# Applying the level masks of a blocked triangular inverse on VectorE, at the eviction of the product, instead of on GpSimd, on the matrix

## The chip, the cores and the metric

The kernel runs on one core of one Trainium2 chip. The metric is device microseconds of one execution. The runs of the kernel before took 2085.66, 2087.73 and 2091.40 us; the median is 2087.73 us.

## What is computed

The reference is one inference step of a two-layer decoder over a prompt of 256 tokens and 8 sampled sequences of 4 tokens. Layer 0 has a mixer of two head groups (attention with forgetting, and RWKV-7 time mixing, 8 heads of 64 each) and a dense feed-forward block; layer 1 has a pooling mixer and a mixture of 8 experts. The change lies in the prompt's RWKV-7 time mixing. Per head it is a recurrence of a 64 x 64 state over the tokens:

```python
def step(S, inp):
    r_t, w_t, k_t, v_t, kk_t, a_t = inp
    sa = jnp.einsum('bhvk,bhk->bhv', S, -kk_t)
    S = S * w_t[:, :, None, :] + sa[..., None] * (kk_t * a_t)[:, :, None, :] + v_t[..., None] * k_t[:, :, None, :]
    return S, jnp.einsum('bhvk,bhk->bhv', S, r_t)
```

The kernel computes it by chunks of 64 tokens. Inside a chunk the dependence of each `sa` on the earlier ones is a strictly triangular 64 x 64 matrix A per head, and the chunk needs the inverse of I - A.

## The kernel before, in words

One program drives five engines, each with its own instruction list; semaphores order them. Every engine works its list strictly in the order in which the program has it, and VectorE's helper `do` also waits for each instruction to end before the next.

The 256 prompt tokens are four chunks (n = 0 to 3), done in two pairs. For a pair, TensorE first makes the products of both chunks (`products`, L1250): a bank for each parity of heads, which VectorE masks into the tile `gt` (L1978), and two transposes, which ScalarE copies out. `gt[n % 2]` holds for each of 8 heads 64 columns of A and 64 columns of a second matrix; the heads of even and odd number sit in the two halves of the 128 partitions.

`invert` (L1265) then builds the inverse of I - A in LEVELS = 6 levels: at level lv, blocks of size 2^lv along the diagonal are already inverted, and pairs of them are joined into blocks of twice the size. The running inverse is kept as `tb` and, transposed, as `tt`. Each level needs the part of A that couples the two blocks of a pair, and the constant `levels` (L93) holds 6 masks of 64 x 64 that select it. A level, for both chunks of the pair:

- GpSimd multiplies A (from `gt`) by the level's mask into the tile `nm`, two instructions a chunk, one for each half of the partitions (`level`, L2192; the multiplication is L2197). Before it overwrites `nm` it waits until the product of the level before has read it.
- TensorE multiplies `nm` by the running inverse `tb` (at level 0 by the identity) into a bank, 8 products of 64 x 64, one for each head (L1278). ScalarE copies the bank into the tile `xb` (L1646).
- TensorE multiplies `xb` with `tt` in both orders into two banks (L1289 and L1294; at the last level only the second).
- VectorE adds the banks to `tb` (L1993) and `tt` (L1995): four adds of 128 x 256 a level for the pair, two at the last. At level 0 it adds the identity to `xb` and to `nm` instead (L1988, L1989).

TensorE's matmuls go through a helper and all stand at line 1004; its order is both chunks' first product, then both chunks' update products.

After each level VectorE works off three operations of another job (`some(3)`, L1996): the recurrence of the 8 sampled sequences, 4 steps of 8 operations on 128 x 2048 elements (L1956 to L1963, 32 in all). They start when the sample vectors have come back through memory by DMA (`svec_loaded`). The sixth operation of each step, L1961, needs a product of values and keys that GpSimd makes (`value_key`, L2200, multiplication L2206, 128 x 2048). There is one tile for it, so the product of step t waits until L1961 of the step before has read the tile (`vk_used`). GpSimd makes these four products after levels 1 and 4 of the first pair and levels 1 and 3 of the second (`after_level`, L2210). Behind the level-0 masks it also copies A into the tile `lu` (L2219).

Behind the inverse comes `advance` (L1297) for one chunk after the other, each step feeding the next: TensorE makes u, ScalarE copies it, TensorE makes sa out of the finished inverse `tt`, ScalarE copies it, TensorE makes the change of the state and the chunk's outputs y. VectorE adds the change to the state (L2004) and scales it (L2008). TensorE starts the next pair's products after both chunks of the pair.

The time mixing ends in a normalization whose result gives `mix_ready`; SP starts the weight loads of what follows only then (L2334).

Of the kernel before, what the change touches and what calls it, by code (L numbers as in the profile page):

```python
# [20 lines left out]
ALU = mybir.AluOpType  # L21
# [12 lines left out]
HC = HW // P  # L34
# [14 lines left out]
L = 64  # L49
# [22 lines left out]
def constants():  # L72
# [4 lines left out]
    def put(name, a):  # L77
        at, n = CONST[name]
        c[:a.shape[0], at:at + n] = a.reshape(a.shape[0], n)
# [12 lines left out]
    put("eyes", (s == t) * 1.0)  # L92
    put("levels", np.concatenate([((s // (2 * m) == t // (2 * m)) & (s // m % 2 == 0) & (t // m % 2 == 1)) * 1.0  # L93
                                  for m in (1 << i for i in range(LEVELS))], 1))
# [152 lines left out]
def kth(n, lv):  # L247

    return 2 * LEVELS * (n // 2) + 2 * lv + n % 2
# [29 lines left out]
def build_program(nc, a, y_p, y_s, k_p, k_s, v_p, v_s, lf_p, lf_s, st_p, st_s, sh_p, sh_s, pool_p, pool_s):  # L279

    ctx = ExitStack()
    with ctx:
# [719 lines left out]
        def _(pe):  # L1002
# [262 lines left out]
            def invert(pair):  # L1265

                for lv in range(LEVELS):
                    for i in range(2):
                        n = 2 * pair + i
                        k = LEVELS * n + lv  # L1270
                        pe.wait_ge(s("nm_ready"), kth(n, lv) + 1)
                        if lv:
                            pe.wait_ge(s("t_ready"), t_count(n, lv - 1))
                        b = banks.open(pe, f"x_{k}", (s("xb_ready"), kth(n, lv) + 1))
                        for h in range(H):
                            c, o = h // 2, own(h % 2)
                            rhs = K("eyes")[o] if lv == 0 else tb[o, i, c, :]
                            last = mm(b[o, L * c:L * (c + 1)], nm[o, i, c, :], rhs, True, True)  # L1278
                        last.then_inc(s("x_mm"), 1)
# [201 lines left out]
        def _(act):  # L1481
# [151 lines left out]
            for pair in range(NCH // 2):  # L1633
                for n in (2 * pair, 2 * pair + 1):
# [4 lines left out]
                    for a_ in range(2):  # L1639
                        o = own(1 - a_)  # L1640
                        for dst in (sav, su):
                            copy(of(dst[o, n % 2], a_), of(vt[o], a_), s("vt_ready") if a_ and dst is su else chain)
                for lv in range(LEVELS):
                    for n in (2 * pair, 2 * pair + 1):
                        act.wait_ge(s("x_mm"), kth(n, lv) + 1)
                        copy(xb[:, n % 2].rearrange("p h k -> p (h k)"), banks[f"x_{LEVELS * n + lv}"][:, 0:HC * L], s("xb_ready"))  # L1646
                    if pair + lv == 0:

                        for a_ in range(2):
                            for c in range(HC):  # L1650
                                copy(lu[own(a_), :, 2 * c + a_, :], ar[own(a_), c, :, 0, :], s("lu_own"))
                for n in (2 * pair, 2 * pair + 1):
# [73 lines left out]
        def _(dve):  # L1726
# [247 lines left out]
            for pair in range(NCH // 2):  # L1974
# [6 lines left out]
                for lv in range(LEVELS):  # L1981
                    for n in (2 * pair, 2 * pair + 1):
                        i = n % 2
                        if lv == 0:
                            dve.wait_ge(s("x_mm"), kth(n, lv) + 1)
                            dve.wait_ge(s("xb_ready"), kth(n, lv) + 1)
                            idb = spread(K("eyes"), 1, HC)
                            do(TT(tb[:, i], xb[:, i], idb, ALU.add), s("t_ready"))  # L1988
                            do(TT(tt[:, i], nm[:, i], idb, ALU.add), s("t_ready"))  # L1989
                            continue  # L1990
                        if lv < LEVELS - 1:
                            dve.wait_ge(s("t_mm"), t_mms(n, lv) - 1)
                            do(TT(fh(tb[:, i]), fh(tb[:, i]), banks[f"t_{n}{lv}"][:, 0:HC * L], ALU.add), s("t_ready"))  # L1993
                        dve.wait_ge(s("t_mm"), t_mms(n, lv))
                        do(TT(fh(tt[:, i]), fh(tt[:, i]), banks[f"tt_{n}{lv}"][:, 0:HC * L], ALU.add), s("t_ready"))  # L1995
                    some(3)  # L1996
# [130 lines left out]
        def _(pool):  # L2127
# [63 lines left out]

            def level(n, lv):  # L2192

                for a_ in range(2):
                    o = own(a_)
                    mask = spread(K("levels")[o, L * lv:L * (lv + 1)], 1, HC)
                    me.step(pool.tensor_tensor(nm[o, n % 2], of(gt[o, n % 2], a_)[:, :, 0:L], mask, ALU.mult),  # L2197
                            s("nm_ready") if a_ else s("pool_chain"))
# [10 lines left out]

            after_level = {(0, 1): 0, (0, 4): 1, (1, 1): 2, (1, 3): 3}  # L2210
            for pair in range(NCH // 2):
                both = (2 * pair, 2 * pair + 1)
                for n in both:
                    pool.wait_ge(s("gt_ready"), 2 * n + 2)
                    level(n, 0)
                for n in both:
                    for a_ in range(2):
                        o = own(1 - a_)
                        me.step(pool.tensor_copy(of(lu[o, n], a_), of(gt[o, n % 2], a_)[:, :, 0:L]),  # L2219
                                s("lu_ready") if a_ else s("pool_chain"))  # L2220
                for lv in range(1, LEVELS):
                    for n in both:
                        pool.wait_ge(s("x_mm"), kth(n, lv - 1) + 1)
                        if lv == 1:
                            pool.wait_ge(s("t_ready"), t_count(n, 0))
                        level(n, lv)
                    if (pair, lv) in after_level:
                        value_key(after_level[pair, lv])
            pool.wait_ge(*once("fst_copied"))
# [148 lines left out]
```

## Time and profile before

| | us |
|---|---|
| median of three runs | 2087.73 |
| the profiled execution | 2089.39 |
| its span, first to last instruction | 2087.5 |
| TensorE busy | 1784.7 (85%) |
| VectorE busy | 413.1 (20%) |
| ScalarE busy | 249.6 (12%) |
| GpSimd busy | 192.6 (9%) |

The mean granted clock of TensorE is 0.898 of full speed over the span. The tables of the page average over stages of different kinds: the stage of the change, some 165 us from about 345 us on, is 8% of the span, and there VectorE and GpSimd are the busy engines. The profile calls the engines PE (matmuls), PEld (TensorE's weight loads), DVE (VectorE), ACT (ScalarE), POOL (GpSimd) and SP. Tiles that lie in a common buffer have that buffer's name there: `gt`, `nm`, `xb` and `lu` are "ring", `tb` and the value-key tile "other", `tt` is "wide", the banks of PSUM are "bank", and the masks "const".

### The profile page before, as it was taken

Reading aid. Unit: us, or ns where it says so; the run is one execution under the profiler, and the core shown is the slowest. Engines: PE = TensorE matmul, PEld = TensorE weight load, DVE = VectorE, ACT = ScalarE, POOL = GpSimd, SP = SyncE. Lnnn points to the kernel's source line nnn. Section 1 sums busy time; section 2 is a strip of 40 time slices with the busy share of each in tenths; the row PEclk is TensorE's granted clock in tenths of the full one; section 3 lists DMA queues with packets and bytes.
Section 4 is the critical chain, followed back from the end, with each engine's and each line's share of the span. In section 5 each row is a group of like instructions: output and inputs, shape, how many; then the busy total and the mean of one; then the engine's idle time right before and its main releaser. Section 6 shows DMA issues by size and latency. Waiting matters only on the chain.

```text
span 2087.5 us, 25877 instructions
## 1 busy us (share of the span) xinstructions
PE 1784.7 (85%) x10676; PEld 1305.8 (63%) x10677; DVE 413.1 (20%) x726; ACT 249.6 (12%) x491; POOL 192.6 (9%) x207
## 2 busy tenths in 40 slices
PE   6997696557799999789769999789999799997784
PEld 3765354455577777564349999339995389953331
DVE  2013524964211111562000000000001000010002
ACT  2121243011200000231000001010001000010101
POOL 4003502662000000030000000000000000000001
PEclk8998586565899999989979999999999999999897
DMA  9751042000735555704985555999779997889995
GB/s 340 270 199 62 24 122 53 3 1 26 271 131 202 202 182 197 256 12 150 390 311 212 211 200 195 354 391 357 275 268 338 390 389 256 289 313 389 392 391 214
DMA packets 235292, 481.61 MB, mean 231 GB/s; under 512 B 16575, under 2 KB 90691, under 8 KB 234803
## 3 DMA queue, kind: packets, MB, share of 16 engines
q1 hardware_dynamic: 229755, 471.91, 62.5%
q0 software_dynamic: 3904, 5.44, 0.8%
q10 hardware_dynamic: 1568, 3.34, 0.4%
q8 instruction: 47, 0.77, 0.2%
q14 instruction: 18, 0.15, 0.0%
HBM read 473.12 MB, written 7.90 MB: 230 GB/s over the span
## 4 chain that ended last, share of the span: by engine, by line
PE 69%; DMA 16%; DVE 5%; POOL 4%; issue 3%; SPq 2%; ACT 2%; POOLq 0%; ACTq 0%; DVEq 0%
PE bank L1004 67%; DMA ring<-in_moe_w_up 14%; POOL ring L2197 2%; DMA ring<-in_ada_w 1%; POOL other L2206 1%; ACT ring L1486 1%; SPq L2319 1%; SPq L2284 0%; DVE ring L1870 0%; DVE ring L1861 0%; DVE wide L1778 0%; DVE wide L1762 0%; SPq L836 0%; PE bank L1137 0%; DVE wide L2087 0%
## 5 line engine op out<-in xcount | busy, mean ns | idle before, releaser
L1004 PE MATMUL bank<-wide,ring 128*128 128x144 f32 (+4 forms) x4240 | 696.9, 332 | 27.9 <-issue 15.6
L1004 PEld LDWEIGHTS bank<-wide,ring 128*128 128x128 f32 (+2 forms) x4240 | 618.4, 191 | 106.1 <-issue 40.2
L1004 PE MATMUL bank<-ring,wide 128*64 128x384 f32 (+2 forms) x1600 | 295.0, 525 | 89.7 <-DMA ring<-in_moe_w_up 75.4
L1004 PE MATMUL bank<-other,ring 128*128 128x144 f32 (+3 forms) x2016 | 290.8, 317 | 48.9 <-POOL ring L2197 28.6
L1004 PEld LDWEIGHTS bank<-other,ring 128*128 128x128 f32 (+1 forms) x2016 | 266.4, 191 | 73.9 <-POOL ring L2197 30.2
L1004 PEld LDWEIGHTS bank<-ring,wide 128*64 128x64 f32 (+1 forms) x1600 | 122.8, 158 | 250.5 <-issue 231.9
L1004 PE MATMUL bank<-ring,other 128*64 128x512 f32 x560 | 128.0, 596 | 8.4 <-ACT other L729 8.4
L795 DVE TENSOR_TENSOR other<-other,bank 128x288 f32<-128x288 f32 (+3 forms) x48 | 21.4, 446 | 500.5 <-PE bank L1004 500.5
L777 DVE TENSOR_TENSOR other<-other,bank 64x512 f32<-64x512 f32 (+1 forms) x40 | 24.5, 612 | 458.5 <-ACT other L726 458.5
L2263 POOL TENSOR_TENSOR small<-const 128x1 f32<-128x1 f32 x1 | 0.2, 193 | 1136.3 <-DMA expert_rows<-other 1136.3
L1004 PE MATMUL bank<-ring 128*64 128x64 f32 (+6 forms) x468 | 77.7, 398 | 13.4 <-ACT ring L1486 8.8
L1004 PEld LDWEIGHTS bank<-ring,other 128*64 128x64 f32 x560 | 38.4, 137 | 75.4 <-issue 64.2
L751 ACT ACTIVATE other<-bank 128x288 f32<-128x288 f32 (+3 forms) x48 | 19.4, 404 | 498.5 <-PE bank L1004 498.5
L1004 PEld LDWEIGHTS bank<-ring 128*64 128x64 f32 (+4 forms) x468 | 48.0, 202 | 39.8 <-ACT ring L1486 13.5
L2197 POOL TENSOR_TENSOR ring<-ring,const 64x256 f32<-64x256 f32 x48 | 65.6, 1367 | 54.9 <-DVE ring L1978 46.7
L1004 PEld LDWEIGHTS bank<-const,other 64*128 64x128 f32 (+2 forms) x408 | 49.3, 182 | 32.3 <-issue 28.2
L1486 ACT ACTIVATE ring<-bank 128x512 f32<-128x512 f32 (+8 forms) x110 | 45.4, 437 | 176.4 <-PE bank L1004 113.8
L1004 PE MATMUL bank<-const,other 64*128 64x64 f32 (+2 forms) x408 | 59.0, 281 | 0.0
L726 ACT ACTIVATE other<-bank 64x512 f32<-64x512 f32 (+1 forms) x40 | 21.6, 541 | 308.5 <-PE bank L1004 308.5
L1004 PE MATMUL bank<-ring,silucT 128*32 128x512 f32 x384 | 48.0, 631 | 6.0 <-DMA ring<-in_ada_w 6.0
L1486 ACT ACTIVATE other<-bank 128x512 f32<-128x512 f32 (+4 forms) x48 | 24.4, 525 | 170.2 <-PE bank L1004 147.9
L1004 PE MATMUL bank<-wide,const 128*128 128x288 f32 (+1 forms) x100 | 37.1, 515 | 7.7 <-ACT wide L1667 3.2
(331 smaller groups left out, 998.1 us busy)
## 6 DMA issues: line engine op xcount, KB each, us to landing
ring<-in_moe_w_gate SPq DMA_DIRECT2D x32, 2048.0 KB, 13.0
ring<-in_moe_w_up SPq DMA_DIRECT2D x32, 2048.0 KB, 16.7
ring<-in_moe_w_down SPq DMA_DIRECT2D x32, 2048.0 KB, 16.8
ring<-in_ada_w SPq DMA_DIRECT2D x24, 2048.0 KB, 14.0
ring<-in_moe_w_gate SPq DMA_DIRECT2D x32, 1536.0 KB, 12.5
ring<-in_moe_w_up SPq DMA_DIRECT2D x32, 1536.0 KB, 16.3
ring<-in_moe_w_down SPq DMA_DIRECT2D x32, 1536.0 KB, 16.4
ring<-in_w_in SPq DMA_DIRECT2D x5, 2048.0 KB, 12.5
```

What stands on the lines that cost most here:

```text
L726: act.activation(sg[0:HALF, part, 0:P * n], B[part][HALF:P, 0:P * n], ACT.Silu).then_inc(s("moe_silu"), 2)
L751: act.activation(sg[:, p % 2, 0:w], B[2 * (p % 2)][:, 0:w], ACT.Silu).then_inc(s("moe_silu"), 1)
L777: dve.tensor_tensor(ea[0:HALF, part, 0:P * n], sg[0:HALF, part, 0:P * n], B[part][0:HALF, 0:P * n], ALU.mult)\
L795: dve.tensor_tensor(eaT[:, 2 * p:2 * p + n, 0:k], sg[:, p % 2, 0:n * k].rearrange("p (c q) -> p c q", c=n), B[2 * (p % 2) + 1][:, 0:n * k] ...
L1004: return pe.matmul(out, lhsT, rhs, start=start, stop=stop, skip_group_check=True)
L1486: me.give(act.activation(out, in_, ACT.Copy), sem)
L2197: me.step(pool.tensor_tensor(nm[o, n % 2], of(gt[o, n % 2], a_)[:, :, 0:L], mask, ALU.mult), s("nm_ready") if a_ else s("pool_chain"))
L2206: me.step(pool.tensor_tensor(vk, spread(sval[:, t, :], 2, DH), spread(svec[:, t, 3, :], 1, 32), ALU.mult), s("vk_ready"))
L2263: me.step(pool.tensor_tensor(small[:, 50:51], ident[:, 0:1], ident[:, 0:1], ALU.add), s("pool_chain"))
L2319: sp.dma_start(svec[2 * H * q + f:2 * H * (q + 1):2].rearrange("p t i k -> p (t i) k"), scratch[q].rearrange("t i h k -> h (t i) k")).then ...
```

## The change

From level 1 on the product is made with all of A, straight out of `gt`, and the mask is applied to the product: VectorE multiplies the bank by the mask as it writes `xb`. The mask is therefore given for the product's rows and columns instead of A's (transposed for all levels but the first). At level 0 GpSimd still masks A into `nm`, and VectorE copies the product. ScalarE no longer copies into `xb`; its eight copies into `lu` (L1651) now come ahead of the first pair's inverse. TensorE no longer waits for `nm` beyond level 0. VectorE takes each level's two masked evictions ahead of that level's adds. GpSimd's list for a pair becomes: level-0 masks, `lu` copies, two `value_key` products.

```diff
--- before.py
+++ after.py
@@ -90,7 +90,8 @@
     put("chunk", np.where(t < L, s < t, s <= t - L) * 1.0)
     s, t = p % L, np.arange(L)[None, :]
     put("eyes", (s == t) * 1.0)
-    put("levels", np.concatenate([((s // (2 * m) == t // (2 * m)) & (s // m % 2 == 0) & (t // m % 2 == 1)) * 1.0
+    put("levels", np.concatenate([((s // (2 * m) == t // (2 * m)) & ((s if m == 1 else t) // m % 2 == 0)
+                                   & ((t if m == 1 else s) // m % 2 == 1)) * 1.0
                                   for m in (1 << i for i in range(LEVELS))], 1))
     put("fold", (p % 32 == np.arange(9)[None, :]) * 1.0)
     put("heads", (np.arange(H)[:, None] == np.arange(32)[None, :] // NT) * 1.0)
@@ -1268,14 +1269,16 @@
                     for i in range(2):
                         n = 2 * pair + i
                         k = LEVELS * n + lv
-                        pe.wait_ge(s("nm_ready"), kth(n, lv) + 1)
                         if lv:
                             pe.wait_ge(s("t_ready"), t_count(n, lv - 1))
+                        else:
+                            pe.wait_ge(s("nm_ready"), n + 1)
                         b = banks.open(pe, f"x_{k}", (s("xb_ready"), kth(n, lv) + 1))
                         for h in range(H):
                             c, o = h // 2, own(h % 2)
                             rhs = K("eyes")[o] if lv == 0 else tb[o, i, c, :]
-                            last = mm(b[o, L * c:L * (c + 1)], nm[o, i, c, :], rhs, True, True)
+                            lhs = nm[o, i, c, :] if lv == 0 else gt[o, i, h, 0:L]
+                            last = mm(b[o, L * c:L * (c + 1)], lhs, rhs, True, True)
                         last.then_inc(s("x_mm"), 1)
                     for i in range(2):
                         n = 2 * pair + i
@@ -1640,15 +1643,11 @@
                         o = own(1 - a_)
                         for dst in (sav, su):
                             copy(of(dst[o, n % 2], a_), of(vt[o], a_), s("vt_ready") if a_ and dst is su else chain)
-                for lv in range(LEVELS):
-                    for n in (2 * pair, 2 * pair + 1):
-                        act.wait_ge(s("x_mm"), kth(n, lv) + 1)
-                        copy(xb[:, n % 2].rearrange("p h k -> p (h k)"), banks[f"x_{LEVELS * n + lv}"][:, 0:HC * L], s("xb_ready"))
-                    if pair + lv == 0:
-
-                        for a_ in range(2):
-                            for c in range(HC):
-                                copy(lu[own(a_), :, 2 * c + a_, :], ar[own(a_), c, :, 0, :], s("lu_own"))
+                if pair == 0:
+
+                    for a_ in range(2):
+                        for c in range(HC):
+                            copy(lu[own(a_), :, 2 * c + a_, :], ar[own(a_), c, :, 0, :], s("lu_own"))
                 for n in (2 * pair, 2 * pair + 1):
                     act.wait_ge(s("u_mm"), n + 1)
                     copy(ub[:, n % 2].rearrange("p h k -> p (h k)"), banks[f"u{n}"][:, 0:HC * DH], s("u_ready"))
@@ -1980,10 +1979,15 @@
                               spread(K("chunk"), 1, HC), ALU.mult), s("gt_ready"))
                 for lv in range(LEVELS):
                     for n in (2 * pair, 2 * pair + 1):
+                        dve.wait_ge(s("x_mm"), kth(n, lv) + 1)
+                        x = banks[f"x_{LEVELS * n + lv}"][:, 0:HC * L].rearrange("p (c t) -> p c t", c=HC)
+                        if lv == 0:
+                            do(dve.tensor_copy(xb[:, n % 2], x), s("xb_ready"))
+                        else:
+                            do(TT(xb[:, n % 2], x, spread(K("levels")[:, L * lv:L * (lv + 1)], 1, HC), ALU.mult), s("xb_ready"))
+                    for n in (2 * pair, 2 * pair + 1):
                         i = n % 2
                         if lv == 0:
-                            dve.wait_ge(s("x_mm"), kth(n, lv) + 1)
-                            dve.wait_ge(s("xb_ready"), kth(n, lv) + 1)
                             idb = spread(K("eyes"), 1, HC)
                             do(TT(tb[:, i], xb[:, i], idb, ALU.add), s("t_ready"))
                             do(TT(tt[:, i], nm[:, i], idb, ALU.add), s("t_ready"))
@@ -2189,11 +2193,11 @@
                 me.step(pool.tensor_copy(zv[own(a_), :, :, 1 - a_, :], by_chunk(rp[:, PV:PV + HC, :])[own(a_)]),
                         once.give("zv_ready") if a_ else s("pool_chain"))
 
-            def level(n, lv):
+            def level(n):
 
                 for a_ in range(2):
                     o = own(a_)
-                    mask = spread(K("levels")[o, L * lv:L * (lv + 1)], 1, HC)
+                    mask = spread(K("levels")[o, 0:L], 1, HC)
                     me.step(pool.tensor_tensor(nm[o, n % 2], of(gt[o, n % 2], a_)[:, :, 0:L], mask, ALU.mult),
                             s("nm_ready") if a_ else s("pool_chain"))
 
@@ -2207,25 +2211,18 @@
                         s("vk_ready"))
 
 
-            after_level = {(0, 1): 0, (0, 4): 1, (1, 1): 2, (1, 3): 3}
             for pair in range(NCH // 2):
                 both = (2 * pair, 2 * pair + 1)
                 for n in both:
                     pool.wait_ge(s("gt_ready"), 2 * n + 2)
-                    level(n, 0)
+                    level(n)
                 for n in both:
                     for a_ in range(2):
                         o = own(1 - a_)
                         me.step(pool.tensor_copy(of(lu[o, n], a_), of(gt[o, n % 2], a_)[:, :, 0:L]),
                                 s("lu_ready") if a_ else s("pool_chain"))
-                for lv in range(1, LEVELS):
-                    for n in both:
-                        pool.wait_ge(s("x_mm"), kth(n, lv - 1) + 1)
-                        if lv == 1:
-                            pool.wait_ge(s("t_ready"), t_count(n, 0))
-                        level(n, lv)
-                    if (pair, lv) in after_level:
-                        value_key(after_level[pair, lv])
+                for t in range(2):
+                    value_key(2 * pair + t)
             pool.wait_ge(*once("fst_copied"))
             store(st_p[0, 0].rearrange("(c a) v k -> (a v) c k", a=2), bkt[:, 0, 0:HC, :])
             pool.wait_ge(s("sy_ready"), NT)
```

## Rows read from the trace of the kernel before

**Rows 1.** The chain of waits over the whole span: shares by line

```profile
by line: PE bank L1004 67.0%; DMA ring<-in_moe_w_up 14.2%; issue 2.7%; POOL ring L2197 2.5%; DMA ring<-in_ada_w 1.1%; POOL other L2206 0.9%; ACT ring L1486 0.6%; SPq L2319 0.5%; SPq L2284 0.5%; DVE ring L1870 0.4%; DVE ring L1861 0.4%; DVE 
```

**Rows 2.** The same chain in order of time, first pair: start, us, what

```profile
395.52 3.15 issue
398.67 4.81 PE bank L1004 x80
```

**Rows 3.** Timeline, VectorE, first pair: start, us, instruction [idle before, releaser]

```profile
361.29 2.29 DVE L1956 TENSOR_TENSOR ring<-ring 128x2048 f32<-128x2048 f32 x1 [2.59 <-DMA ring<-sample_operands]
...
369.24 0.42 DVE L1993 TENSOR_TENSOR other<-other,bank 128x256 f32<-128x256 f32 x1
...
404.17 2.29 DVE L1962 TENSOR_TENSOR ring<-ring 128x2048 f32<-128x2048 f32 x1
406.49 0.88 DVE L1995 TENSOR_TENSOR wide<-wide,bank 128x256 f32<-128x256 f32 x2
```

**Rows 4.** Stretch, length, busy us (x count) of PE, PEld, DVE, ACT, POOL; PEclk; DMA share, GB/s

```profile
361.30:407.40 46.10, 24.12 (x454) 23.00 (x454) 44.97 (x33) 3.84 (x10) 36.37 (x18) 0.61 0.10 34
438.87:489.50 50.63, 23.77 (x475) 22.71 (x477) 44.23 (x32) 4.23 (x11) 38.66 (x22) 0.66 0.01 2
```

**Rows 5.** Timeline, VectorE, second pair

```profile
438.87 2.70 DVE L1958 TENSOR_TENSOR ring<-ring 128x2048 f32<-128x2048 f32 x1
...
449.75 0.42 DVE L1993 TENSOR_TENSOR other<-other,bank 128x256 f32<-128x256 f32 x1 [2.72 <-PE bank L1004]
...
452.32 0.42 DVE L1995 TENSOR_TENSOR wide<-wide,bank 128x256 f32<-128x256 f32 x1 [0.43 <-PE bank L1004]
...
463.42 3.99 DVE L1956 TENSOR_TENSOR ring<-ring 128x2048 f32<-128x2048 f32 x1
...
488.64 0.87 DVE L1995 TENSOR_TENSOR wide<-wide,bank 128x256 f32<-128x256 f32 x2
```

**Rows 6.** Groups of VectorE from 345 to 512: x count, busy us, mean ns

```profile
L1993 DVE TENSOR_TENSOR other<-other,bank 128x256 f32<-128x256 f32 x16 | 6.7, 421 | 4.4 <-PE bank L1004 4.0
L1978 DVE TENSOR_TENSOR ring<-bank,const 128x512 f32<-128x512 f32 x8 | 5.5, 692 | 14.5 <-PE bank L1004 14.4
```

**Rows 7.** TensorE's update products of two levels, then stretches as in rows 4 (clock before last two)

```profile
448.57 1.06 PE L1004 MATMUL bank<-ring,wide 64*64 64x64 f32 x16
...
463.98 0.66 PE L1004 MATMUL bank<-ring,wide 64*64 64x64 f32 x16
464.44 0.66 PE L1004 MATMUL bank<-wide,ring 64*64 64x64 f32 x16
...
448.50:452.70 4.20, 3.70 (x70) 3.51 (x66) 1.65 (x4) 0.38 (x1) 4.04 (x3) 0.54 0.03 6
...
463.90:466.50 2.60, 2.14 (x74) 2.00 (x69) 2.60 (x1) 0.38 (x1) 2.52 (x2) 1.00 0.00 0
```

**Rows 8.** Timeline, TensorE and ScalarE: level 5 and the recurrence of each pair's first chunk

```profile
400.45 1.95 PE L1004 MATMUL bank<-wide,ring 64*64 64x64 f32 x32
402.33 1.12 PE L1004 MATMUL bank<-ring 128*64 128x64 f32 x16
...
403.50 0.38 ACT L1486 ACTIVATE ring<-bank 128x256 f32<-128x256 f32 x1 [2.38 <-PE bank L1004]
...
407.01 1.12 PE L1004 MATMUL bank<-ring,wide 64*64 64x64 f32 x16 [3.56 <-issue]
409.00 8.43 PE L1004 MATMUL bank<-ring 128*64 128x64 f32 x64 [0.87 <-ACT ring L1486]
...
490.71 8.43 PE L1004 MATMUL bank<-ring 128*64 128x64 f32 x64 [0.87 <-ACT ring L1486]
```

**Rows 9.** GpSimd: its masks (ns min/median/max), then its timeline in the second pair

```profile
L2197 POOL TENSOR_TENSOR ring<-ring,const x48: 715/724/2688, 348.8 to 482.8; 64x256 f32<-64x256 f32 x48
...
436.54 2.02 POOL L2219 COPY ring<-ring 64x256 f32<-64x256 f32 x4
...
461.65 3.62 POOL L2206 TENSOR_TENSOR other<-ring 128x2048 f32<-128x2048 f32 x1
```

## The prediction

> **What bounds the kernel now.** The change touches one stage, the blocked inverse with the recurrence behind it: about 345 to 510 us of the span. I read the chain of waits first. It puts GpSimd's mask line at 2.5% of the span, 52 us, the largest item outside the matmuls and weight loads [rows 1]. Taken at its word, GpSimd paces the inverse, and a change that takes 40 of its 48 masks away must pay. The same chain in order of time has an unexplained 3.15 us of "issue" ahead of the last level's products [rows 2], a hint that something else ended last.
>
> So I read VectorE's timeline for the first pair of chunks [rows 3]. After the sample vectors land, at 361.29, it never pauses: the level-5 adds at 406.49, for one, start 0.03 us after the sample operation that ends at 406.46. By window it is busy 44.97 us of 46.10, with 33 instructions [rows 4]; gaps of 0.03 us between them make the rest. Its last wait, 2.59 us, was on the DMA ahead of this stretch. VectorE, not GpSimd, sets the first pair. Its load is 15 sample operations of 2.29 us or more and 18 adds of 0.42 us.
>
> The second pair is mixed: 44.23 us busy in 50.63 [rows 4]. At level 1 VectorE waits for products that GpSimd's masks held up, with adds at 449.75 to 452.32, spaced by the matmuls, and later levels run back to back again [rows 5].
>
> **The change, part by part.** Everything off VectorE's chain costs nothing here: ScalarE loses 24 copies and does its eight block copies a little earlier, well before the products that need them; GpSimd loses 40 masks; the product reads its weights from another tile of the same shape. No DMA is added or moved. The value-key multiplications move ahead of other GpSimd work: the second waits for an operation of VectorE's level 1, with nothing urgent queued behind it; the third I cost below; the fourth, last in the loop, waits for a level-1 operation of the second pair.
>
> *One level, 1 to 4.* Before, a level's four adds take 1.82 us (0.42 and a 0.03 gap each), because ScalarE's copy and TensorE's update products run while VectorE does its sample operations. Now the mask stands behind the sample operations in VectorE's queue, and the update products behind the mask, so they run while VectorE waits. The mask of 128x256 from PSUM has no row. Its bounds are 0.42 us (adds of that size with one PSUM operand) and 0.69 us (the masked eviction of twice the size) [rows 6]; I take 0.42, the same element count. Then: gap and mask 0.45; 0.10 to the first matmul; TensorE start to first add 1.18 (448.57 to 449.75); three pitches to the fourth add, 2.57 (449.75 to 452.32); the add, 0.45. Sum 4.75 us, against 1.82: **+2.93 a level** [rows 5, 7]. The second chunk's mask lies under the first one's matmuls. That is at TensorE's lower level, 1.2 GHz: 0.86 us a group. At 2.4 GHz the pitch is 0.47 and the sum 3.2 us. Those fast groups came straight behind a busy stretch, and after a pause the granted clock was 0.54 again [rows 7]. After the change each level's update products come first after some 6 us of idle TensorE, so I take the lower level.
>
> *First pair.* Its level-0 sample operations start at 361.29 in both, set by the DMA; the two level-0 copies that VectorE takes over (at most 0.45 us each) fit into the 2.59 us that it waited there [rows 3]. Four levels: +11.7. The 12 sample operations of levels 1 to 4 took 37.2 us (369.24 to 406.46) less 16 adds, 29.9 us; without GpSimd's masks beside them I price them at 2.32 with the gap, 27.8: **-2.1**. *Level 5 and the recurrence:* before, 10.94 us from the first add (406.49) to the end of the chunk's output products (409.00 and 8.43). Products, the u step and its copy were over while VectorE was busy. Now: 0.55 to the first matmul, 1.88 for both update groups, 1.55 for u and its copy, 0.04, then 10.42 from the start of the sa step: 14.44 us [rows 8]. **+3.5.** The three sample operations after level 5 lie under the output products, as now. First pair: +13.1.
>
> *Second pair.* The third value-key multiplication, before behind level-1 masks, now follows GpSimd's copies that end at 438.56 [rows 9], just as VectorE reaches its last level-0 adds. These two don't run side by side: with the 3.62 us multiplication from 461.65 on GpSimd, VectorE's operation from 463.42 took 3.99 us, that is 2.29 after the other's end at 465.27 [rows 5, 9]. So I let it hold VectorE to 442.3 and put about 1 us of adds behind: sample operations from 443.3 instead of 438.87, **+4.4**. Level 0's copies are inside that. Then 14 sample operations at 2.32 and four levels at 4.75 give 51.5 us, where 438.87 to 488.64 took 49.8: **+1.7**, since 10 us of waits and collisions disappear with GpSimd's masks. The tail: 14.44 against 10.50 (488.64 to 490.71 and 8.43): **+3.9** [rows 5, 8]. Second pair: +10.0.
>
> The Trainium skill (SBUF — State Buffer, Who interferes with whom) says that a VectorE instruction with two SBUF inputs and a GpSimd one that reads SBUF exclude each other for a whole instruction, and one with a single SBUF input does not collide. By it, too, the masks from PSUM would go unhindered and the third multiplication would hold VectorE back; without it the sum would be about 3.6 us less.
>
> Sum: 13.1 + 10.0 = **+23.1 us**. Nothing absorbs it: the weight loads behind the stage wait for the stage's result in SP's queue (L2334). Against the profiled execution, 2089.39 (span 2087.5), this gives 2112.5. The shown median is 1.66 lower; on that footing I forecast **2111 us**.
>
> **Rivals.** *GpSimd really is the pace* (2052 us). If the sample operations had room to spare, the masks' 52 us on the chain would fall away but for the eight level-0 ones (8 x 0.72 = 5.8) and VectorE would add 24 masks and copies (24 x 0.45 = 10.8): -35.6. For it: the chain [rows 1]. Against it: VectorE without a gap through the first pair [rows 3, 4]. It decides only if VectorE's sample operations can slip behind the adds of the next level, and the queue is in order. The Trainium skill (GPSIMD Engine Reference, 4.1 Engine selection) advises VectorE for elementwise products, where GpSimd is about twice as slow for two inputs. Here this holds instruction by instruction: a median of 0.724 us for half the partitions, up to 2.69, against 0.42 for all of them [rows 6, 9]. It would say faster; it doesn't speak of a queue that is already full. I give 4%.
>
> *TensorE stays at 2.4 GHz* (2095 us). Eight levels at 3.2 instead of 4.75 take back 12.4, the two tails 1.75 each (two groups, u and sa at the fast rows' length): +7.2. For it: it was granted 1.00 in parts of the second pair. Against: bursts of five us and pauses of six, and 1.2 GHz after the pauses [rows 7]. 19%.
>
> *The fast clock and no collision* (2091 us). If the third multiplication also slips under other work, another 3.6 goes: +3.6, inside the measurement. 9%.
>
> *Collisions reach the new masks* (2118 us). If masks from PSUM are held up as well, the second and fourth multiplication stop VectorE for 3.62 us each: +7.2. The adds from PSUM kept 0.42 beside GpSimd all along [rows 6], so 6%.
>
> **Numbers.** Forecast 62%, the rivals as above. Within 0.3%, 6.3 us, is about what a measurement of this kernel can't tell from no change. Faster by more: 4%, and 1% for what I don't see: 0.05. Same: 0.09 for the third rival, 0.10 with the edge of the second. Slower: 0.85. The range runs from the warm clock, 2094, to the collision case with a little for masks at 0.69 instead of 0.42 (up to 0.27 on each of ten levels' first masks): 2119.
>
> **What would show it.** VectorE's timeline should have, at each of levels 1 to 4, a mask pair of 0.42, a wait of about 0.8 us for TensorE, then four adds 0.86 apart; its sample operations should be 2.29 apart from a few; the chain should name VectorE and TensorE in place of L2197; the two output products should end some 13 and 23 us later than at 417.4 and 499.1. I am wrong if the level-5 adds of the first pair come at or before 406, if the adds are spaced by less than 0.5 us, or if the third value-key multiplication leaves the level-0 adds of the second pair alone.

## The result, and the profile after

| | before | after |
|---|---|---|
| median of four runs, us | 2087.0 | 2107.73 |
| lowest to highest | 2085.66 to 2091.4 | 2106.57 to 2111.64 |
| profiled execution, its span | 2089.39, 2087.5 | 2107.15, 2105.3 |
| GpSimd busy | 192.6 | 133.0 |
| ScalarE busy | 249.6 | 240.0 |
| VectorE busy | 413.1 | 418.4 |

The change makes the kernel slower, by 1.0%: ratio 1.01, 95% interval 1.0087 to 1.0113, 20.7 us between the medians. The forecast was 2111, its range 2094 to 2119. The busy times say the opposite of the result: GpSimd and ScalarE together lost 69 us of work, VectorE gained 5.

The page of the kernel after, parts 1 and 4 (busy time of each engine; shares of the chain of waits):

```profile
PE 1782.7 (85%) x10676; PEld 1304.6 (62%) x10677; DVE 418.4 (20%) x750; ACT 240.0 (11%) x467; POOL 133.0 (6%) x167
...
PE 69%; DMA 16%; DVE 9%; SPq 2%; issue 2%; ACT 2%; POOL 0%; DVEq 0%; POOLq 0%; ACTq 0%
```

GpSimd is gone from the chain, just as one would wish who had read it as the bound [rows 1]. The time went elsewhere, and VectorE's timeline of the kernel after has it. Here is a whole level of the first pair (start, us, instruction [idle before, releaser]); it answers to [rows 3]:

```profile
369.23 2.29 DVE L1958 TENSOR_TENSOR ring<-ring 128x2048 f32<-128x2048 f32 x1
371.56 2.29 DVE L1959 TENSOR_TENSOR ring<-ring 128x2048 f32<-128x2048 f32 x1
373.88 2.29 DVE L1960 TENSOR_TENSOR ring<-ring,other 128x2048 f32<-128x2048 f32 x1
376.21 0.88 DVE L1987 TENSOR_TENSOR ring<-bank,const 128x256 f32<-128x256 f32 x2
377.92 0.42 DVE L1997 TENSOR_TENSOR other<-other,bank 128x256 f32<-128x256 f32 x1 [0.83 <-PE bank L1005]
378.78 0.42 DVE L1999 TENSOR_TENSOR wide<-wide,bank 128x256 f32<-128x256 f32 x1 [0.43 <-PE bank L1005]
379.63 0.42 DVE L1997 TENSOR_TENSOR other<-other,bank 128x256 f32<-128x256 f32 x1 [0.43 <-PE bank L1005]
380.48 0.42 DVE L1999 TENSOR_TENSOR wide<-wide,bank 128x256 f32<-128x256 f32 x1 [0.43 <-PE bank L1005]
380.94 2.29 DVE L1961 TENSOR_TENSOR ring<-ring 128x2048 f32<-128x2048 f32 x1
...
387.91 0.88 DVE L1987 TENSOR_TENSOR ring<-bank,const 128x256 f32<-128x256 f32 x2
```

The masks (L1987) take 0.88 for two. Then VectorE stands before every one of the four adds, 0.83 and three times 0.43 us, because TensorE gets its input only with the masks. Mask to next sample operation is 380.94 - 376.21 = 4.73 us; with the three sample operations behind it the level takes 11.70 us, to the next masks at 387.91. TensorE's timeline of the same level:

```profile
376.69 1.12 PE L1005 MATMUL bank<-ring,wide 64*64 64x64 f32 x16 [6.75 <-DVE ring L1987]
377.60 1.06 PE L1005 MATMUL bank<-wide,ring 64*64 64x64 f32 x16
378.45 1.06 PE L1005 MATMUL bank<-ring,wide 64*64 64x64 f32 x16
379.30 1.06 PE L1005 MATMUL bank<-wide,ring 64*64 64x64 f32 x16
```

It idled 6.75 us, then worked at a pitch of 0.85 us, 1.2 GHz; the granted clock of this stretch is in the table below. Stretches of the kernel after by window, as in [rows 4]: levels 1 to 4 of the first pair; the level-0 sample operations and levels 1 to 4 of the second; and the products above:

```profile
364.62:411.32 46.70, 20.45 (x384) 19.55 (x384) 37.61 (x37) 0.00 (x0) 3.62 (x1) 0.65 0.00 1
453.01:504.46 51.45, 21.67 (x406) 20.64 (x402) 42.19 (x39) 0.00 (x0) 5.66 (x1) 0.63 0.00 1
376.20:381.00 4.80, 4.31 (x80) 4.31 (x82) 2.59 (x7) 0.00 (x0) 3.62 (x1) 0.50 0.00 0
```

In the first line VectorE is busy 37.61 of 46.70 us. The kernel before needed 37.25 us for the same levels:

```profile
369.24:406.49 37.25, 19.57 (x368) 18.61 (x368) 36.29 (x28) 3.46 (x9) 28.55 (x17) 0.64 0.01 1
```

Its VectorE was busy 36.29 us of them. So 1.3 of the 9.45 us more are work, and 8.1 are VectorE standing still. TensorE's products took as long as before (19.57 us for 368 of them, 20.45 for 384; mean granted clock 0.64 and 0.65): here the change did not slow them, it uncovered them. Over the stage, the groups of VectorE put the waits before the adds down to TensorE:

```profile
L1999 DVE TENSOR_TENSOR wide<-wide,bank 128x256 f32<-128x256 f32 x20 | 8.4, 421 | 9.3 <-PE bank L1005 9.3
L1997 DVE TENSOR_TENSOR other<-other,bank 128x256 f32<-128x256 f32 x16 | 6.7, 420 | 10.1 <-PE bank L1005 10.1
```

19.4 us of idle time stand ahead of these adds (last columns). Before it was 6.6: 4.4 ahead of L1993 [rows 6] and 2.2 ahead of L1995:

```profile
L1995 DVE TENSOR_TENSOR wide<-wide,bank 128x256 f32<-128x256 f32 x20 | 8.4, 421 | 2.2 <-PE bank L1004 1.6
```

The stage, from the first sample operation to the start of the last chunk's output products, went from 140.3 us (361.29 to 501.61) to 163.1 (356.66 to 519.80): **+22.8 us**. Its end before, then its start and end after:

```profile
501.61 7.58 PE L1004 MATMUL bank<-ring 128*64 128x64 f32 x48 [0.88 <-ACT ring L1486]
...
356.66 2.29 DVE L1955 TENSOR_TENSOR ring<-ring 128x2048 f32<-128x2048 f32 x1 [4.35 <-DMA ring<-sample_operands]
...
519.80 7.58 PE L1005 MATMUL bank<-ring 128*64 128x64 f32 x48 [0.88 <-ACT ring L1489]
```

The span shows only 17.8 of it because this execution reached the stage 4.6 us earlier. That is scatter ahead of the stage: 3.9 of the 4.6 us are there already at an instruction well ahead of the changed code (VectorE's L1914 at 315.34 before, the same one as L1913 at 311.43 after). In the ten profiles of this document that instruction comes anywhere from 310.27 to 315.54, and the kernels with GpSimd's masks (311.73, 313.71, 315.34) lie among the others.

### The profile page after: what moved, and what is told of

It is laid out like the page before. It is cut to its first block, busy times and chain, and to the rows that moved or that the text cites. A ratio compares the mean times of both kernels' runs of the same rounds, so it can differ in the third digit from the quotient of the medians.

```text
span 2105.3 us, 25837 instructions
## 1 busy us (share of the span) xinstructions
PE 1782.7 (85%) x10676; PEld 1304.6 (62%) x10677; DVE 418.4 (20%) x750; ACT 240.0 (11%) x467; POOL 133.0 (6%) x167
## 4 chain that ended last, share of the span: by engine, by line
PE 69%; DMA 16%; DVE 9%; SPq 2%; issue 2%; ACT 2%; POOL 0%; DVEq 0%; POOLq 0%; ACTq 0%
PE bank L1005 68%; DMA ring<-in_moe_w_up 14%; DMA ring<-in_ada_w 1%; SPq L2316 1%; ACT ring L1489 0%; DVE ring L1957 0%; SPq L2281 0%; DVE ring L1960 0%; DVE ring L1961 0%; DVE ring L1959 0%; DVE ring L1958 0%; DVE ring L1869 0%; DVE wide L1777 0%; DVE ring L1860 0%; DVE wide L1761 0%
## 5 line engine op out<-in xcount | busy, mean ns | idle before, releaser
L1005 PEld LDWEIGHTS bank<-ring,wide 128*64 128x64 f32 (+1 forms) x1600 | 122.1, 161 | 306.4 <-issue 235.2
L752 ACT ACTIVATE other<-bank 128x288 f32<-128x288 f32 (+3 forms) x48 | 19.4, 404 | 498.5 <-PE bank L1005 498.5
L1489 ACT ACTIVATE ring<-bank 128x512 f32<-128x512 f32 (+8 forms) x86 | 36.0, 452 | 206.3 <-PE bank L1005 145.5
L2052 DVE TENSOR_TENSOR other<-other,bank 128x288 f32<-128x288 f32 x22 | 10.0, 454 | 163.8 <-PE bank L1005 163.8
```

The source lines that it names most:

```text
L752: act.activation(sg[:, p % 2, 0:w], B[2 * (p % 2)][:, 0:w], ACT.Silu).then_inc(s("moe_silu"), 1)
L1005: return pe.matmul(out, lhsT, rhs, start=start, stop=stop, skip_group_check=True)
L1489: me.give(act.activation(out, in_, ACT.Copy), sem)
L2052: do(TT(ffact[:, i % 2, n % 4, :], ffsilu[:, n % 2, :], banks[f"up{n}"][:, 0:N], ALU.mult), s("act_ready"))
```

## Experiments

My theory, **A**: VectorE's list is full, and the change puts a request of TensorE's (the masks) directly ahead of the use of its answer (the adds), so the four groups of products between them, 3.7 us a level at the lower clock (376.69 to 380.36), run while VectorE waits: 2.1 us of idle time a level (0.83 and three times 0.43). Rivals: **B**, the masks are dearer or disturbed on VectorE; **C**, GpSimd's value-key products do the damage in their new places; **D**, the clock alone.

**One sample operation between request and answer.**

```diff
  # masked evictions of both chunks
+ some(1 if lv else 0)
  # adds of both chunks
- some(3)
+ some(2 if lv else 3)
```

> The changed kernel with one of each level's three sample operations moved from behind the adds to between the masked evictions and the adds (levels 1 to 5); the number of operations is the same. Theory (the loss is VectorE waiting for the update products that now stand behind its masks): the 2.3 us operation fills the wait, a level takes about 9.7 us instead of 11.7 (0.9 masks, 2.32, adds until 5.05, two operations), eight levels give back 16 us: about 2092 us, 1.002 of the kernel before, and the waits of 0.83 and 0.43 us ahead of the adds mostly disappear from VectorE's timeline. Rival (the loss is the masks' own time on VectorE and the handover to TensorE): the masks and handovers are all still there, no more than 2 us change, 2106 to 2108.

Measured: 2100.45 us, ratio to the kernel before 1.0061 (1.0045 to 1.0078); 7.3 us less than after. VectorE's timeline of this kernel:

```profile
377.28 4.96 DVE L1961 TENSOR_TENSOR ring<-ring 128x2048 f32<-128x2048 f32 x1
...
388.75 0.88 DVE L1987 TENSOR_TENSOR ring<-bank,const 128x256 f32<-128x256 f32 x2
389.66 2.29 DVE L1956 TENSOR_REDUCE ring<-ring 128x32 f32<-128x2048 f32 x1
391.98 0.42 DVE L1998 TENSOR_TENSOR other<-other,bank 128x256 f32<-128x256 f32 x1
...
398.45 0.88 DVE L1987 TENSOR_TENSOR ring<-bank,const 128x256 f32<-128x256 f32 x2
...
461.60 4.06 DVE L1961 TENSOR_TENSOR ring<-ring 128x2048 f32<-128x2048 f32 x1
```

The level is 9.70 us (388.75 to 398.45) where the kernel after has 11.70, as theory A priced it (about 9.7), and no add of it waits. The total fell short. The stage gave back 11.1 us of the 16 expected (358.70 to 510.71, 152.0 us); 4.4 of the rest are the two long rows of L1961, 4.96 and 4.06 instead of 2.29. The end of the sample operation before it, L1960, releases GpSimd's value-key product, and L1961 now begins while that product still runs (376.48 to 380.10 and 459.89 to 463.51 on GpSimd). So C holds for a part, in this order of the list. The total gave back 7.3 us, 3.8 less than the stage: 2.0 of it is that this execution reached the stage later (358.70 against 356.66), the rest has no explanation here.

**No sample operations in the list at all**, on both kernels: the recurrence of the samples comes behind the inverse of both pairs.

```diff
- some(3)
...
- # value_key products inside the pairs
+ for t in range(NT): value_key(t)      # behind both pairs
```

> The kernel before with all 32 sample operations and the four value-key products moved behind the recurrence, so that VectorE has only the adds between the levels. About 70 us of sample operations then stand alone behind the recurrence, so the total may be above 2087. Theory (the sample operations in VectorE's queue set the pace of the inverse, not GpSimd): a level falls from 9 to 10 us to about 4 to 5.5, set by TensorE and GpSimd. Rival (GpSimd sets the pace by itself): a level stays above 7 us. To be set against the same move on the changed kernel.

> The changed kernel with the same move: all sample operations and value-key products behind the recurrence. Theory (the change loses only because its masks and update products queue with the sample operations): without them the change costs nothing; a level takes 3.5 to 5.2 us, and the total is within 2 us of, or up to 8 us below, the kernel before with the same move. Rival (masks on VectorE are slower whatever else it does): the total is some 20 us above the kernel before with the same move.

Measured: 2102.23 us (2099.1 to 2106.47) for the masks on GpSimd, 2104.72 (2102.11 to 2107.11) for the masks on VectorE; their runs overlap. One line each of VectorE's timeline at two neighbouring levels, masks on GpSimd:

```profile
364.15 0.42 DVE L1993 TENSOR_TENSOR other<-other,bank 128x256 f32<-128x256 f32 x1 [1.36 <-PE bank L1004]
...
367.34 0.42 DVE L1993 TENSOR_TENSOR other<-other,bank 128x256 f32<-128x256 f32 x1 [1.37 <-PE bank L1004]
```

and masks on VectorE:

```profile
361.51 0.42 DVE L1987 TENSOR_TENSOR ring<-bank,const 128x256 f32<-128x256 f32 x1
...
364.66 0.43 DVE L1987 TENSOR_TENSOR ring<-bank,const 128x256 f32<-128x256 f32 x1
```

A level is 3.19 us in the first and 3.15 in the second, shorter than expected for either (4 to 5.5, 3.5 to 5.2); one level of the second, from 364.66, took 4.57. In the first GpSimd does set the pace (9.53 us for 12 masks without a pause, 0.79 each, four a level), and taking it away gains nothing, since the new loop through VectorE is as long. B falls: with nothing else in the list the masks cost no more on VectorE than on GpSimd. The 2.5 us between the medians, just over the 2 expected, are less than the 3.3 that one add lost (3.73 us at 402.67) to a value-key product which this edit puts into the second pair.

**The list spread, on both kernels.** From level 2 on (in the second pair from level 1) one sample operation stands between masks and adds; one stands behind the adds of each level, three behind the last, and the rest lie behind the state updates of the recurrence and ahead of an eviction of the second pair, where VectorE waited for TensorE. The third value-key product comes earlier. The same order of VectorE's list was put on the kernel before.

```diff
+ some(pair * (n % 2))                  # ahead of the evictions into gt
...
  # masked evictions of both chunks
+ some((0, pair, 1, 1, 1, 1)[lv])
  # adds of both chunks
- some(3)
+ some((pair, 1, 1, 1, 1, 3)[lv])
...
  # scale the chunk's state
+ some(3)
...
- for t in range(2): value_key(2 * pair + t)
+ for t in (range(3) if pair == 0 else range(3, 4)): value_key(t)
```

> The changed kernel with the sample operations spread: none at the first pair's level 0, two a level (one between masks and adds, one behind the adds), three behind level 5, three behind each state update, and the third value-key product made while the first pair's recurrence runs. Theory: a level takes about 7.4 us instead of 11.7, the wait for the sample vectors and the collision at the second pair's level 0 go, some 50 us less: about 2057 us, 0.986 of the kernel before. Rival (products and handovers set the level at above 9 us, or the operations behind the state updates delay the recurrence): 2075 or more.

> The kernel before (masks on GpSimd, ScalarE copies) with VectorE's sample operations spread just as in the run spread_after: two a level, the rest behind level 5 and the state updates; the value-key products after levels 1, 4 and 5 of the first pair and 3 of the second. Theory (GpSimd's masks set the pace as soon as VectorE is relieved, since each can be held up by a two-input sample operation): a level takes about 8 us against 7.4 in spread_after, the total 2073 to 2080, above spread_after's 2069.4. Rival (the change costs whatever the order of VectorE's list): the total is below spread_after's, 2066 or less.

Measured: 2069.4 us with the change, ratio 0.9909 (0.9892 to 0.9926), and 2071.21 without it, 0.9919 (0.9896 to 0.9941). By totals the two can't be told apart. In their profiles, from the start of GpSimd's first value-key product, which the landing of the sample vectors releases in both (359.08 and 359.74), to the last chunk's output products (481.14 and 486.54), it is 122.1 us with the change and 126.8 without; that is one execution of each. So the masks on VectorE, which cost 20.7 us in the old order, cost nothing or gain a few us in the new one, and what separates the kernels is the order of the list. Without the change the total came out below the 2073 to 2080 expected and above the rival's 2066: products that GpSimd's masks held up keep VectorE waiting at some levels only (2.01 us ahead of 370.64, 2.80 ahead of 396.15). With the change the total missed the 2057 expected by 12. The VectorE timeline with the change:

```profile
372.27 0.88 DVE L1988 TENSOR_TENSOR ring<-bank,const 128x256 f32<-128x256 f32 x2
373.19 2.29 DVE L1958 TENSOR_TENSOR ring<-ring 128x2048 f32<-128x2048 f32 x1
375.51 0.42 DVE L1999 TENSOR_TENSOR other<-other,bank 128x256 f32<-128x256 f32 x1
...
379.65 0.88 DVE L1988 TENSOR_TENSOR ring<-bank,const 128x256 f32<-128x256 f32 x2
...
384.72 4.06 DVE L1961 TENSOR_TENSOR ring<-ring 128x2048 f32<-128x2048 f32 x1
```

The level is 7.38, as worked out. What is missing are four long instructions like the last row: 4.92, 4.06 and 4.06 for sample operations, 3.56 for a pair of state updates of 0.87. Their excess is 2.63 + 1.77 + 1.77 + 2.69 = 8.9 us of the 12, all beside value-key products.

**The third value-key product in the first pair's list**, alone, on the kernel after (the last line of the diff above).

> The changed kernel with one edit: the third value-key product is made at the end of the first pair's list on GpSimd instead of after the second pair's copies. Theory (it is what held VectorE's level-0 add of the second pair for 3.72 us): that add falls to 0.42 to 0.50 us, the second pair starts its sample operations 3.3 us earlier, the total is 2104 to 2105. Rival (the long add has another cause, or the collision only moves): the add stays long or another operation of 128 x 2048 becomes about 3.6 us longer, the total stays at 2107 to 2108.

In the kernel after, the start of the second pair has the collision that the prediction put there, GpSimd's third product beside VectorE's level-0 adds:

```profile
448.10 3.68 POOL L2210 TENSOR_TENSOR other<-ring 128x2048 f32<-128x2048 f32 x1
...
448.33 3.72 DVE L1993 TENSOR_TENSOR wide<-ring,const 128x256 f32<-128x256 f32 x1
...
453.01 2.29 DVE L1957 TENSOR_TENSOR ring<-ring 128x2048 f32<-128x2048 f32 x1
```

With the product moved, the same add:

```profile
450.74 0.42 DVE L1993 TENSOR_TENSOR wide<-ring,const 128x256 f32<-128x256 f32 x1
...
452.11 2.29 DVE L1957 TENSOR_TENSOR ring<-ring 128x2048 f32<-128x2048 f32 x1
```

From the last eviction to the first sample operation it is 6.10 us (446.01 to 452.11) instead of 9.18 (443.83 to 453.01). The total doesn't show the 3.1 us: 2108.01 (2104.25 to 2108.16), no better than 2107.73. The stage is 2.0 us shorter; 1.1 went back where the second pair's output products took 8.43 us instead of 7.33, at a granted clock of 0.50 instead of 0.62. The term is shown in the trace, its worth in the total is not.

**TensorE kept busy.** Six idle products of 128x512 a level, into a bank of their own, behind the update products; nothing reads them.

```diff
+ if lv:
+     b = banks.open(pe, f"warm_{pair}{lv}", ...)
+     for _ in range(6): mm(b[:, :], ident, const[:, 0:512], True, True)
```

> The changed kernel with six idle products of 128 x 512 on TensorE in each level from 1 on, behind the level's two first products, into a spare bank that nobody reads: they keep TensorE busy while VectorE does its sample operations. Theory (the update products run at 1.2 GHz because TensorE pauses before them): the granted clock is 1.0 at most levels, the adds come 0.47 us apart instead of 0.86, a level takes 10.2 us instead of 11.7; up to 12 us less over eight levels and up to 3.5 at the two tails: 2092 to 2098. Rival (the spacing is not the clock's, or not on the path): 2107 or more, the more so where an idle product still runs as the masks end.

Measured: 2093.18 us (ratio 1.0025, 1.0014 to 1.0036), 14.5 less than after. TensorE's timeline of this kernel, a level as above:

```profile
386.20 0.68 PE L1005 MATMUL bank<-ring,wide 64*64 64x64 f32 x16 [1.86 <-DVE ring L1991]
386.71 0.63 PE L1005 MATMUL bank<-wide,ring 64*64 64x64 f32 x16
```

and VectorE's:

```profile
385.72 0.88 DVE L1991 TENSOR_TENSOR ring<-bank,const 128x256 f32<-128x256 f32 x2
387.00 0.42 DVE L2001 TENSOR_TENSOR other<-other,bank 128x256 f32<-128x256 f32 x1 [0.39 <-PE bank L1005]
387.46 0.42 DVE L2003 TENSOR_TENSOR wide<-wide,bank 128x256 f32<-128x256 f32 x1
...
395.82 0.88 DVE L1991 TENSOR_TENSOR ring<-bank,const 128x256 f32<-128x256 f32 x2
```

The groups are 0.47 us apart instead of 0.85, 2.4 GHz (granted clock 1.00 from 386.20 to 388.10), the adds likewise; the level is 10.10 against 11.70. This is the prediction's rival "TensorE stays at 2.4 GHz" made true, at 2093 where it said 2095. So at the full clock the kernel after loses 14.5 us less, as D has it; in the stage the profile shows 12.7 of it (355.61 to 506.08, 150.5 us), and that execution was the fastest of eight (2087.83). How much idle products would give the kernel before was not run. D alone doesn't hold. Over the levels of the first pair the mean clock is no lower after the change than before it (0.65 and 0.64 above), over those of the second hardly (0.63, before 0.66 [rows 4]). And with one sample operation between request and answer, a level with the same three sample operations is 9.70 us at 1.2 GHz (granted clock 0.50 from 389.20 to 393.00 in that kernel), less than the 10.10 at the full clock here.

**The collisions taken out of the spread kernel.** The value-key tile is given free one sample operation later (by L1961 instead of L1960, so that the next GpSimd product meets a mask from PSUM and the reduction), the first product waits for level 2, and two other operations of the list change places.

```diff
- do(TT(sst, sst, vk, ALU.add), s("vk_used"))
- do(TT(sprod, sst, rows(t, 4), ALU.mult))
+ do(TT(sst, sst, vk, ALU.add))
+ do(TT(sprod, sst, rows(t, 4), ALU.mult), s("vk_used"))
...
+ pool.wait_ge(s("xb_ready"), kth(0, 2) + 1)
```

> The run spread_after with its collisions avoided: the value-key products start behind the operation that follows their release (and the first behind the first pair's second mask level), so that they run beside masks, adds from PSUM and a reduction; two operations instead of three behind the second state update, and one moved behind the second pair's first evictions. Theory: the four lengthened operations of spread_after (4.92, 4.06, 3.56 and 4.06 us against 2.29, 2.29, 0.87 and 2.29) go back to their own length and the second pair's evictions come some 3 us earlier: 2058 to 2062. Rival (they lengthen for another cause): no more than 3 us less than spread_after's 2069.4.

Measured: **2059.78 us**, ratio to the kernel before 0.9868 (0.9851 to 0.9886), the fastest of all. VectorE's timeline:

```profile
376.90 0.88 DVE L1988 TENSOR_TENSOR ring<-bank,const 128x256 f32<-128x256 f32 x2
...
381.96 2.29 DVE L1961 TENSOR_TENSOR ring<-ring 128x2048 f32<-128x2048 f32 x1
384.28 0.88 DVE L1988 TENSOR_TENSOR ring<-bank,const 128x256 f32<-128x256 f32 x2
385.20 2.29 DVE L1962 TENSOR_REDUCE ring<-ring 128x32 f32<-128x2048 f32 x1
```

and GpSimd's product beside it:

```profile
384.39 3.62 POOL L2214 TENSOR_TENSOR other<-ring 128x2048 f32<-128x2048 f32 x1 [18.06 <-DVE ring L1961]
```

From 384.39 to 388.01 GpSimd multiplies, and neither the masks from PSUM nor the reduction is lengthened. No sample operation of this kernel is longer than 2.29 us. The 9.6 us from the spread kernel answer to the 8.9 us of excess counted there; the operations that changed places are in the 9.6 too, and no run separates them. The Trainium skill (SBUF — State Buffer, Who interferes with whom) has the rule: two SBUF inputs on VectorE exclude a GpSimd instruction that reads SBUF, one SBUF input or a `tensor_reduce` doesn't. All rows shown here agree: 3.72 for an add of two SBUF tiles, 0.42 for adds from PSUM, 2.29 for the reduction.

## Why the prediction was right

- **VectorE, not GpSimd, sets the first pair**: right. Removing GpSimd from the chain gained nothing, and the spread list gains 17 us without touching GpSimd's masks. Three readings on the way were off and move no term of the sum: issue, at 2.7%, is a larger item of the chain than L2197 [rows 1]; at level 2 of the second pair the adds were still spaced by the matmuls (460.52 to 462.97, waits of 0.32 to 0.43 us); and the operation at 463.42 ended 2.14 us after the product, not 2.29.
- **A level, +2.93 to 4.75**: right in every part, to 0.07 us. Masks at 0.42 (the lower bound, as chosen), 0.83 us wait, adds 0.85 to 0.86 apart; 4.73 measured. That TensorE would be at 1.2 GHz was the choice on which the sum stood; the idle products show that 14.5 us hung on it.
- **First pair, +13.1**: from the first sample operation to the end of its first output products, 56.14 us became 69.07, +12.9. Levels 1 to 4 gave +9.45 (forecast 11.7 - 2.1 = 9.6), the tail 14.41 (forecast 14.44).
- **Second pair, +10.0**: 81.71 became 91.60, +9.9, but two sizes were off, by +1.4 and -1.5, and that they cancelled is luck. *Start:* forecast +4.4, measured +5.8. The collision took its 3.3; on top of it the pair's own products ran at a lower clock (granted 0.53 from 438.73 to 447.40, against 0.86 from 430.43 to 435.50 before; the 16 matmuls of 64x128 took 3.09 us at 440.63 against 1.71), 2.45 us that the prediction left out. *Levels 1 to 4:* 453.01 to 504.46, 51.45 us, +1.7 as forecast. *Tail:* forecast +3.9, measured 12.87 against 10.50, +2.4: the output products took 7.33 instead of 8.43 us and sa 0.68 instead of 1.12, at a higher granted clock (0.62 over the output products against 0.50), which the prediction didn't have there and no run here isolates.
- **The sum**, +23.1: measured +22.8 in the stage. The output products of the two first chunks end 8.3 and 18.2 us later by the clock of the trace (425.73 and 517.33), 12.9 and 22.8 with the earlier start taken off, where the forecast had 13 and 23. The forecast of the median is 3.3 us high, 2.1 of it the amount by which the medians differ less than the stage does, 0.7 the median of before, which is 2087.0 with the fourth run.
- **The rivals.** "GpSimd really is the pace" is out by the result; it becomes true, at 3.19 us a level, where no sample operations are in the list, and at some levels where they are spread. The warm clock, held at 19%, is what the idle products made. Collisions did not reach the new masks: the 20 took 0.42 us on average (L1987), and the pair at 376.21, beside a value-key product (from 376.32), 0.88 as elsewhere. The Trainium skill (GPSIMD Engine Reference, 4.1 Engine selection) advises VectorE for such products; instruction for instruction that held (0.42 us against two of 0.72), and the kernel lost 1.0%.

## What to carry to other kernels

Before moving work to the faster engine, look in its timeline whether that engine has gaps, whatever engine the chain of waits names: on an in-order engine without gaps, the moved instruction becomes a request whose answer is used next, and the wait for it is paid in full. Move such work together with the order of the list: put independent operations between the request and the use, and release a neighbour that competes for the same path where it meets instructions that it doesn't hold up. Here the same change costs 20.7 us in the old order and is part of a kernel 28 us faster in a good one. How much of the 28 the kernel before would keep with the tuned order was not run; with the spread order it kept up (2071.21 against 2069.4).

## What had not been expected

- A value-key product on GpSimd comes in between two VectorE instructions that follow each other with a gap of 0.03 us, and the second then waits: 3.72 us at 448.33 for an add that takes 0.42, behind one of the same form that ended at 448.30. A full list on VectorE does not keep GpSimd out; what counts is where the product is released, 8.9 us by the four lengthened operations of the spread kernel.
- Idle matmuls pay in the old order: 60 of them (120 records in the trace), 56.2 us of TensorE's busy time, which nothing reads, took 14.5 us off the kernel after.
- With the idle products, TensorE's update products still ran at 2.4 GHz (0.68 us at 386.20) after 1.86 us without work; in the spread kernel a pause of 2.10 us before 372.75, behind a group at 0.68, was followed by 1.2 GHz (1.12). The length of the pause alone does not decide it: in the tuned kernel a pause of 2.10 us before 362.60 was followed by 2.4 GHz (0.68) and one of 2.10 before 369.98 by 1.2 GHz (1.12), both behind groups at the full clock. What does was not tried.
